# Earlier conversion at four joints and a last output pair computed in token halves

### Which function is being tuned?

```python
# reference, cut
for each of two layers:
    x = x + mix(rmsnorm(x, g_mix))        # layer 0: gated conv + gMLP; layer 1: MLA + mLSTM
    x = x + swiglu(rmsnorm(x, g_ffn))     # 2816 hidden channels
    x = x + sigmoid(rmsnorm(x, g_ple) @ w_ple_gate) * (p @ w_ple_proj)
# second block
h = rmsnorm(x, norm_mix_pre)
merged = sum of sigmoid(gate_b) * branch_b    # gated linear attention, sliding window, pooling
x = x + rmsnorm(merged @ w_out, norm_mix_post)
f = conv_ffn(rmsnorm(x, norm_ffn_pre))        # 2816 hidden channels
x = x + rmsnorm(f, norm_ffn_post)
```

### What was edited?

At the start, the first weight unit and the first two chunks of `x` are loaded in smaller pieces, interleaved, with a semaphore of their own for the first half unit, and ACT loads its table ahead of the data. `high` writes the high part straight from `h`, and then the gained copy for DVE; `together` can start with the products that need the high part alone. In the `ple` stages the last gate unit signals after each chunk, and the first three chunks of the next norm are converted while it runs. In the gated linear attention the keys are taken from their banks earlier, and two small scalings (`tot16`) move behind them. `block_out` runs its first unit alone instead of two together. The last pair of the final down-projection is computed in two halves of 256 tokens, and the sums, factors, updates and stores of the last norm go by the same halves: `last_factor_row`, `last_mean`, `last_factor` and `last_update`, left out below, do for a half of the tokens what `factor_row`, `norm_scale` and `post_update` did for all.

```diff
-            for q in range(X_PARTS):
+            for half in range(2):
+                cut = slice(512 * half, 512 * half + 512)
+                sp.dma_start(ring[:, 0, cut], a["w_even"][16][:, cut]).then_inc(slot_loaded[0] if half else first_loaded, 16)
+                sp.dma_start(h[:, half, :], a["x"][:, half, :]).then_inc(x_loaded[half], 16)
+            for q in range(1, X_PARTS):
                 cut = slice(q * DC // X_PARTS, (q + 1) * DC // X_PARTS)
-                sp.dma_start(h[:, cut, :], a["x"][:, cut, :]).then_inc(x_loaded[q], 16)
+                sp.dma_start(h[:, cut, :], a["x"][:, cut, :]).then_inc(x_loaded[q + 1], 16)
                 for to, src in pieces(q):
                     sp.dma_start(to, src).then_inc(slot_loaded[q], 16)
...
-            pool.wait_ge(slot_loaded[0], loaded[0])
             for half in range(2):
+                pool.wait_ge(slot_loaded[0] if half else first_loaded, 16)
                 cut = slice(512 * half, 512 * half + 512)
...
-            pool.wait_ge(last_row, 1)
-            for c in range(LAST_ON_POOL, DC):
-                v = tmp[:, c % 2, :]
-                nc.gpsimd.tensor_tensor(v, o_last[:, c, :], rstd_row[:], ALU.mult).then_inc(last_made, 1)
-                pool.wait_ge(last_made, c - LAST_ON_POOL + 1)
-                nc.gpsimd.tensor_tensor(h[:, c, :], v, h[:, c, :], ALU.add).then_inc(h_ended, 1)
+            for i, half in enumerate(HALVES):
+                pool.wait_ge(last_row, i + 1)
+                for c in range(LAST_ON_POOL, DC):
+                    v = tmp[:, c % 2, half]
+                    nc.gpsimd.tensor_tensor(v, o_last[:, c, half], rstd_row[:, half], ALU.mult).then_inc(last_made, 1)
+                    pool.wait_ge(last_made, (DC - LAST_ON_POOL) * i + c - LAST_ON_POOL + 1)
+                    nc.gpsimd.tensor_tensor(h[:, c, half], v, h[:, c, half], ALU.add).then_inc(h_ended, 1)
...
-            def together(u, g, n, x, wait_x, order=range(DC), after={}):
+            def together(u, g, n, x, wait_x, order=range(DC), after={}, wait_high=None):
                 for i in range(n):
                     stream.wait_free(pe, g + i)
                 for j, k in enumerate(order):
+                    if j == 0 and wait_high:
+                        for i in range(n):
+                            wait_unit(pe, u + i)
+                            wait_high(k)
+                            for p in range(2):
+                                nc.tensor.matmul(stream.bank(g + i)[:], weight(u + i, k * P)(p), x(k, 0), start=(p == 0), stop=False)
+                        wait_x(k)
+                        for i in range(n):
+                            nc.tensor.matmul(stream.bank(g + i)[:], weight(u + i, k * P)(0), x(k, 1), start=False, stop=False)
+                        continue
...
-                together(u, g, ahead, hn_in, hn_wait(norm_stage))
+                together(u, g, ahead, hn_in, hn_wait(norm_stage), wait_high=high_wait(norm_stage))
...
+                    if stage == "convffn" and pair_no == DC // 2 - 1:
+                        last_pair(u, g + 2 * pair_no)
+                        break
...
+            def last_pair(u, n):
+                def part_of(b, part, i, between={}):
+                    k0, half = sum(DOWN[:part]), HALVES[i]
+                    for k in range(DOWN[part]):
+                        mm = product(stream.bank(n + b - 2 * i)[:, half], weight(u + 2 * part + b, k * P), lambda p: act[:, p, k0 + k, half],
+                                     k0 + k == 0, k0 + k == FC - 1)
+                        if k in between:
+                            between[k]()
+                    return mm
+                for b in range(2):
+                    stream.wait_free(pe, n + b)
+                    wait_unit(pe, u + b)
+                    part_of(b, 0, 0)
+                    stream.wait_done(pe, n + b - 2)
+                    part_of(b, 0, 1).then_inc(down_half, 1)
+                for part in (1, 2):
+                    for b in range(2):
+                        wait_unit(pe, u + 2 * part + b)
+                        mm = part_of(b, part, 0)
+                        if part == 2:
+                            mm.then_inc(first_tokens, 1)
+                part_of(0, 1, 1, {2: lambda: last_norm_sum(0)})
+                part_of(0, 2, 1, {0: lambda: last_factor_row(0)}).then_inc(stream.full[n % BANKS], 1)
+                part_of(1, 1, 1)
+                part_of(1, 2, 1).then_inc(stream.full[(n + 1) % BANKS], 1)
+            def last_norm_sum(i):
+                m, at = base["norm_last"][2] + 2 * i, T // 2 * i
+                pe.wait_ge(sums_made, (DC - 1) * norm_no["norm_last"] + 7 + i)
+                for t in range(HT):
+                    mm = nc.tensor.matmul(work.bank(m)[:, at + t:at + t + 1], SUMS["norm_last"][:, at + t * P:at + (t + 1) * P], ones[:, 0:1],
+                                          start=True, stop=(i == 0))
+                    if i:
+                        if t == 0:
+                            pe.wait_ge(sq_ready, DC * norm_no["norm_last"] + 10)
...
-                features(u + 3, g + DC + 1, DC - 1)
+                features(u + 3, g + DC + 1, DC - 2)
+                n = g + 2 * DC - 1
+                stream.wait_free(pe, n)
+                wait_unit(pe, u + DC + 1)
+                for k in range(DC):
+                    mm = product(stream.bank(n)[:], weight(u + DC + 1, k * P), lambda p: hn_in(k, p), k == 0, k == DC - 1)
+                    mm.then_inc(*((hn_left, 1) if k < DC - 1 else (stream.full[n % BANKS], 1)))
...
                 merged_in = lambda k, p: merged[:, p, k, :]
-                together(u, g, 2, merged_in, lambda k: pe.wait_ge(y_ready, 4 + k + 1))
-                features(u + 2, g + 2, 6, merged_in)
+                stream.wait_free(pe, g)
+                feature_out(u, g, merged_in, wait_x=lambda k: pe.wait_ge(y_ready, 4 + k + 1))
+                features(u + 1, g + 1, 7, merged_in)
...
                 gained, k = gained_bank(stage, c), DC * hn_no[stage]
                 back = 2 if stage == "norm_ffn2" else 1
+                if may_write:
+                    may_write()
+                nc.scalar.activation(hn[:, 0, c, :], h[:, c, :], ACT.Copy, scale=col(GAINS[stage], c)).then_inc(hn_high, 1)
                 if c >= back:
                     scalar.wait_ge(hn_ready, k + c + 1 - back)
-                steps.did(nc.scalar.activation(gained[:], h[:, c, :], ACT.Copy, scale=col(GAINS[stage], c)))
-                steps.settle()
-                if may_write:
-                    may_write()
-                nc.scalar.activation(hn[:, 0, c, :], gained[:], ACT.Copy).then_inc(hi_made, 1)
+                nc.scalar.activation(gained[:], h[:, c, :], ACT.Copy, scale=col(GAINS[stage], c)).then_inc(hi_made, 1)
             def wait_banks(stage):
                 work.wait_free(scalar, base[stage][2])
...
+                for c in range(DC - 2):
+                    n = h_out("convffn", c)
+                    stream.wait_full(scalar, n)
+                    square("norm_last", c, stream.bank(n)[:])
+                    nc.scalar.activation(o_last[:, c, :], stream.bank(n)[:], ACT.Copy, scale=col("ffn_post", c)).then_inc(
+                        stream.done[n % BANKS], 1)
+                scalar.preload_act_table_set(LNEXP)
+                work.wait_free(scalar, m + 1)
+                added = (DC - 1) * norm_no["norm_last"]
+                for i, half in enumerate(HALVES):
+                    if i:
+                        last_row_of(0)
+                    for c in (DC - 2, DC - 1):
+                        n = h_out("convffn", c)
+                        if i == 0:
+                            scalar.wait_ge(first_tokens, c - DC + 3)
+                            scalar.wait_ge(sums_made, added + c - 1)
+                        else:
+                            stream.wait_full(scalar, n)
+                        o = stream.bank(n - 2 * i)[:, half]
+                        to = tmp[:, 2, half] if i and c == DC - 1 else work.bank(m + 2 * i)[:, half]
+                        nc.scalar.activation(to, o, ACT.Square).then_inc(sq_ready, 1)
+                        x = nc.scalar.activation(o_last[:, c, half], o, ACT.Copy, scale=col("ffn_post", c))
+                        if i:
+                            x.then_inc(stream.done[n % BANKS], 1)
+                    rsqrt_guess(HT, "norm_last", HT * i, T // 2 * i, 2 * i)
+                last_row_of(1)
+            def last_row_of(i):
...
+                def high_behind(c):
+                    high(next_stage, c, lambda: scalar.wait_ge(hn_left, (DC - 1) * (stage == "ple1") + c + 1))
                 for c in range(DC):
                     if c == DC - 1:
-                        high(next_stage, 0, lambda: stream.wait_full(scalar, g + 2 * DC - 1))
+                        high_behind(1)
+                        high_behind(2)
                     stream.wait_done(scalar, g + DC + c)
```

(138 more changed lines are left out.)

1 line of the change is left out of this document (added).

### What did one profiled run look like?

The page is one execution under the profiler, slowest core; times in us unless marked ns, Lnnn a source line. Parts: engine busy times, 40 slices in busy tenths (PEclk is TensorE's granted clock), DMA queues, the critical chain, the costliest instruction groups (busy, mean ns, idle before and its releaser), DMA issues.

```text
span 2117.8 us, 25281 instructions
## 1 busy us (share of the span) xinstructions
PE 2061.1 (97%) x9719; PEld 1677.9 (79%) x9719; DVE 785.1 (37%) x1242; ACT 497.4 (23%) x966; POOL 1515.2 (72%) x814
## 2 busy tenths in 40 slices
PE   7999999999999999999999999999999989999997
PEld 6888888888877677888888887787788778888886
DVE  4343222211334665222221132865346334555201
ACT  6112111111343544211111133133201143222101
POOL 7788778777866515778777877553588777777775
PEclk9999999999999999999999999999999999999998
DMA  4233333333222202333333322211233222223232
GB/s 159 85 100 91 97 99 96 100 100 96 96 83 73 60 21 68 97 99 92 96 104 101 97 96 81 69 61 46 65 100 93 92 80 99 90 99 99 93 95 80
DMA packets 67554, 187.85 MB, mean 89 GB/s; under 512 B 6904, under 2 KB 20496, under 8 KB 67472
## 3 DMA queue, kind: packets, MB, share of 16 engines
q1 hardware_dynamic: 66272, 184.08, 27.9%
q10 hardware_dynamic: 1200, 2.63, 0.4%
HBM read 184.59 MB, written 2.10 MB: 88 GB/s over the span
## 4 chain that ended last, share of the span: by engine, by line
PE 91%; DVE 4%; ACT 2%; POOL 2%; DMA 1%; issue 0%; ACTq 0%; POOLq 0%; DVEq 0%
PE stream_bank L919 28%; PE stream_bank L921 28%; PE stream_bank L920 28%; PE stream_bank L1199 1%; POOL s_ring_low L791 1%; DVE s_arena L2697 0%; PE work_bank L1518 0%; POOL s_ring_high L789 0%; PE work_bank L1436 0%; DVE s_hn L2151 0%; PE work_bank L902 0%; ACT s_arena L1837 0%; DVE s_arena L2724 0%; ACT work_bank L1639 0%; DMA s_rows<-in_rows 0%
## 5 line engine op out<-in xcount | busy, mean ns | idle before, releaser
L789 POOL TENSOR_TENSOR s_ring_high<-s_ring,s_zero 128x1024 fp32r<-128x1024 f32 (+2 forms) x361 | 654.6, 1813 | 514.7 <-DMA s_ring<-in_w_up 140.1
L791 POOL TENSOR_TENSOR s_ring_low<-s_ring,s_ring_high 128x1024 fp32r<-128x1024 f32 (+2 forms) x361 | 827.1, 2291 | 28.4
L919 PE MATMUL stream_bank<-s_hn,s_ring_high 128*128 128x512 f32 x1704 | 670.5, 393 | 9.9 <-DVE s_hn L2151 7.0
L921 PE MATMUL stream_bank<-s_hn,s_ring_low 128*128 128x512 f32 x1704 | 665.1, 390 | 0.0
L920 PE MATMUL stream_bank<-s_hn,s_ring_high 128*128 128x512 f32 x1704 | 664.8, 390 | 0.0
L919 PEld LDWEIGHTS stream_bank<-s_hn,s_ring_high 128*128 128x128 f32 x1704 | 320.4, 188 | 84.5 <-issue 13.2
L921 PEld LDWEIGHTS stream_bank<-s_hn,s_ring_low 128*128 128x128 f32 x1704 | 320.2, 188 | 68.5
L920 PEld LDWEIGHTS stream_bank<-s_hn,s_ring_high 128*128 128x128 f32 x1704 | 320.6, 188 | 65.8
L919 PE MATMUL stream_bank<-s_act,s_ring_high 128*128 128x512 f32 x528 | 205.4, 389 | 0.0
L920 PE MATMUL stream_bank<-s_act,s_ring_high 128*128 128x512 f32 x528 | 205.4, 389 | 0.0
L921 PE MATMUL stream_bank<-s_act,s_ring_low 128*128 128x512 f32 x528 | 205.4, 389 | 0.0
(11 more groups left out here) (412 smaller groups left out, 2269.4 us busy)
## 6 DMA issues: line engine op xcount, KB each, us to landing
s_ring<-in_w_up SPq DMA_DIRECT2D x132, 512.0 KB, 3.5
s_ring<-in_w_down SPq DMA_DIRECT2D x24, 512.0 KB, 3.6
s_ring<-in_w_merge SPq DMA_DIRECT2D x24, 512.0 KB, 3.6
s_ring<-in_w_down SPq DMA_DIRECT2D x24, 448.0 KB, 3.3
s_ring<-in_w_ple SPq DMA_DIRECT2D x20, 512.0 KB, 3.6
s_ring<-in_w_even SPq DMA_DIRECT2D x16, 512.0 KB, 3.6
s_ring<-in_w_odd SPq DMA_DIRECT2D x13, 512.0 KB, 3.6
s_ring<-in_w_gla SPq DMA_DIRECT2D x13, 512.0 KB, 3.3
```

Source lines behind the costliest of these rows:

```text
L789: nc.gpsimd.tensor_tensor(hi, ring[:, s, 0:n], zero[:].to_broadcast([P, n]), ALU.add).then_inc(w_high, 1)
L791: nc.gpsimd.tensor_tensor(ring_low[:, s, 0:n], ring[:, s, 0:n], hi.bitcast(F32), ALU.subtract).then_inc(split_ready[s], 1)
L919: nc.tensor.matmul(o, w(0), x(0), start=start, stop=False)
L921: return nc.tensor.matmul(o, w(1), x(0), start=False, stop=stop)
```

### How fast was the old version?

| what | before |
|---|---|
| time, median of 3 (range) | 2118.83 us (2111.8 to 2120.5) |
| profiled execution: its time, its span | 2119.56 us, 2117.8 us |
| PE busy, share of span | 2061.1 us, 97% |
| POOL, DVE, ACT busy | 1515.2, 785.1, 497.4 us |
| granted clock of TensorE, mean | 0.991 |
| PE idle in front of L1394 (keys of the linear attention), released by DVE L2711 | 4.0 us, once |
| PE idle in front of L919, released by POOL L791 (low part of a weight unit) | 6.6 us, 3 times |
| first POOL pass over weights (L832) starts | 7.11 us |
| last matmul group's result taken by ACT L1631 | from 2102.20 us |

### Faster or slower?

New time over old: 0.9907, so faster.

The changed kernel took 2097.63 us, the median of four runs (2096.53 to 2098.91), against 2118.18 us for the kernel before, run beside it: a ratio of 0.9907, 95% interval 0.9892 to 0.9922. It is faster by 20.55 us where 12.5 us were forecast, and lies 1.4 us under the low end of the range. The profiled execution took 2098.38 us with a span of 2096.6 us, so the two traces differ by 21.2 us. The lines of the changed kernel are counted in its own file: L934 to L936 are the three products that were L919 to L921, L803 and L805 are POOL's high and low parts (L789, L791), L1727 is ACT's high part.

The account below looks back on a forecast made before the run. PE, busy 97% of the span, was taken as the bound, leaving only joints and ends to win: start -3, joints some 5, keys a little over 1, end net -3.5, together about -12.5 us, giving 2106 us, range 2099 to 2116.

Parts of the forecast that it names:

- The start: Up to the first matmul and the units after it: a start 2.5 to 3 us earlier, entered as -3 us.
- later units follow, since POOL's conversion paces the first ones: Start: units after the first weight unit also come earlier, as POOL's conversion sets their pace; part of the -3 us.
- The output units: First output unit run alone in `block_out`: claimed to change nothing visible.
- no wait stands there: Output units: the reason given for no gain, that PE has no wait at the first output unit.
- The joints: Converting three chunks under the last gate unit and starting with high parts takes most of PE's waits, some 5 us.
- the 8.1 us that the profile before puts down to DVE's low parts: Joints: PE's wait for DVE's low parts, in four places, of which some 5 us should go.
- The linear attention: Earlier keys take a little over 1 us of PE's 4.0 us wait there.
- The end: Last pair and last norm in halves: about -5.5 us behind the products, +2 us for more matmuls, net -3.5 us.
- the rival in which weight loads set 0.19 us: Last pair: 188 ns weight loads space 256-column matmuls, adding 18 us, ending near 2122 us; slower by any route: chance 0.07.
- The 3.2 us for the updates: End: with half of the tokens done under PE, POOL's remaining passes are half as long, -3.2 us.
- POOL's six passes as 6.4 us: End: time the forecast gave POOL's six passes from 2107.40 us, the basis for halving them.
- the forecast's sum: End, behind the products: shorter passes (-3.2 us), square and row copy halved, DVE's sum gone; about -5.5 us together.

### Why the forecast had the direction right and the size wrong

The forecast was 2106 us (2099 to 2116), 12.5 us gained. The kernel took 2097.63 us against 2118.18, and gained 20.55. The main cause of the measured gain: PE, busy 97% of the time before, lost idle time at the start, at the output units, at the joints behind the gate units and in front of the last feed-forward, and at the first two also the matmuls at half clock behind a wait. By the positions of the same matmuls in the two traces, 6.6 us came from the start, 5.1 from the first output units of the second block, 5.7 from the joints behind the two gate stages, 1.8 from the last feed-forward's start and 1.8 from the end. Single edits bear out the three largest: the output unit run alone, with nothing else changed, took 2111.08 us against 2117.56; the high part written straight from `h`, alone, 2114.64; and the early conversion taken out of the changed kernel cost 6.0 us.

**The start: 3 us forecast, 6.6 in the trace pair (up to 2 of it chance of the run).** The step that failed is "later units follow, since POOL's conversion paces the first ones". POOL did not pace them: it stood idle from 24.83 to 32.53 us, waiting for a small table that ACT requests only behind its loop over eight chunks, and PE then waited 2.57 us for the weight unit behind it. With the new load order alone the first matmul came 2.2 us earlier, as argued, but PE still waited 1.91 us at 33 us and ran at a granted clock of 0.65 behind that (2115.75 us in all, not separable from no change). With the high part written straight from `h` alone, the loop fell from 2.15 to 1.75 us a chunk, POOL was free 4.3 us earlier, and PE led by 4.8 us at 42 us with no earlier first matmul (2114.64 us in all).

**The output units: 0 forecast, 5.1 measured.** The forecast said "no wait stands there". One did: 3.13 us behind POOL's second unit, which PE needs after three products (0.7 us) when two units run together, and only after 24 products (5.4 us at 0.227 us) when the first runs alone. It stood in the profile before, as part of 6.6 us in three waits for POOL: 2.57 us at the start, 0.93 us at 537 us and this one; the forecast did not look up where they lie. Most of the other 2 us are the low clock behind it: with the unit alone, the stretch held 22 matmuls in 4.5 us at a clock of 1.00, against 13 at 0.64.

**The joints: 5 us forecast, 7.5 measured (2.5, 3.2 and 1.8).** The mechanism was right and the term too small. The forecast took most of the 8.1 us that the profile before puts down to DVE's low parts, and left out 1.52 us at the second gate joint, shown without a releaser. Of 9.6 us of waits at the three joints 3.6 are left (1.19 for POOL at the first gate joint, 2.44 in front of the last feed-forward): 6.0 went. Of the remaining 1.5 us, 0.5 are four transposing matmuls in front of the last feed-forward (1.11 us before, 0.65 after), which the kernel with the output unit alone gained as well, so it is not a merit of the new start there. Most of the rest is time around each wait that the wait itself leaves out: the one of 1.52 us lengthened the two steps from one product to the next across it by 1.76 us (1271.42 to 1273.63 us, where two spacings take 0.45). The half clock has no part in the gain at the gate joints: behind their waits the granted clock was 1.00 before the change. Early conversion does the work there: without it, waits of 2.21, 1.49 and 2.17 us came back.

**The linear attention: a little over 1 us forecast, 0.2 measured (a wait of 3.97 us became 3.73).** The keys were moved in front of two small scalings that take 2.20 us in the timeline before. But those two rows were mostly the end of the eight scans in front of them: scans and scalings took 6.5 us together (4.29 + 2.20), and the scans alone take 6.38 after, where the two scalings, now elsewhere, take 0.23. Moving the scalings saves about 0.1 us.

**The end: 3.5 us forecast, 1.8 measured.** The spacing of the 256-column products came out at 0.120 us, as extrapolated, so the rival in which weight loads set 0.19 us did not occur. (That rival was priced at 18 us more; 264 products at 0.19 us against 132 at 0.227 make 20.) The pair lasts 2.7 us longer rather than 2: 1.7 for the products, and about 1 for the first half's sums and factors that run between them. What is left behind the products is 4.5 us shorter rather than 5.5. The 3.2 us for the updates came out, but by luck: the forecast counted POOL's six passes as 6.4 us, which is five of them. All six ran 7.7 us, to 2115.14 us; with half of the tokens a pass took 0.72 us instead of 1.26, so it did not quite halve, and the updates now take 4.6 us. The missing 1 us lies in front of them: from the last square to the first update 5.2 us became 3.8, a gain of 1.4 where the forecast's sum left 2.3. DVE's sum (0.69 us) went and the square and the row copy fell by 0.2 us each, but the chain of tiny operations between them stayed.

The Trainium skill, page "TensorE: Matmul & The Clock Gate" (Wait — 56ns, not 53.3ns?), gives warm back-to-back matmuls as columns over 2.4 GHz plus about 2.5 ns, which would be an estimate of 109 ns for 256 columns and 216 for 512. The trace has 120 and 227, that is columns over 2.4 GHz plus about 13 ns for these products, each of which has a weight load of its own; here the measurement decides.

### What carries over to other kernels?

Look up each wait of the bottleneck engine by its place before putting it to a cause: a total by releaser mixed a wait in the start with one 1,640 us later, and neither was cured by a faster POOL. Follow a blocked engine one step further back than the profile names it: PE waited for POOL, POOL for a table, the table for ACT's loop, and the cheapest cure lay in the loop. Price a wait by the position of the next landmark behind it and read the granted clock there, since the matmuls after it can run at half clock, and did so behind some waits only.

### What did the runs show of the hardware?

Behind some waits of PE the matmuls ran at half clock, which cost 1.5 to 2 us on top of the wait: behind 2.57 and 3.13 us in the kernel before the granted clock was 0.66 and 0.64 over the next 4.5 to 5 us, behind 1.91 us with the new load order alone 0.65, and behind 2.17 us at 1264 us with the early conversion taken back 0.57. Behind other waits the products kept the full spacing of 0.23 us: 1.56 and 1.67 us around 597 us in the kernel before, and 2.21 and 1.49 us around 590 us with the early conversion taken back. So the length of the wait alone does not tell which it will be. The Trainium skill, page "TensorE: Matmul & The Clock Gate" (What's actually happening), says that the gated clock is the default and activity releases it; the trace agrees, in that the spacing came back to 0.23 us only some 3.5 to 4 us into busy matmuls behind the 3.13 and the 2.57 us.

The start of the kernel before varies by itself: two traces of the same code up to 42 us differ there by 1.9 us, and its 21 runs spread over 9 us, while the four of the changed kernel spread over 2.4.
